# Ten RMS norms of a two-block kernel: root and reciprocal per token, spread by matmul

## The chip, the cores and the metric

The kernel runs on one core of a Trainium2 chip. The time is the device time of one execution in microseconds (us); lower is better. Three executions of the kernel before took 2296.09, 2298.45 and 2300.96 us, so the median is 2298.45.

## What is computed

The reference runs two transformer-like blocks, one behind the other, each of two layers, on 256 tokens of width 1024 in fp32. The first block has SwiGLU feed-forward parts, a state-space mixer and a pooling mixer, each behind a modulated RMS norm, and ends in a norm. The second has a projection, a recurrent mixer with sparse attention, an output projection and a norm on either side. The norms are what the change touches:

```python
def rmsnorm(x, g):
    y = x * lax.rsqrt(jnp.mean(x * x, axis=-1, keepdims=True) + EPS)
    return y * g
def modulate(x, g, shift, scale):
    return rmsnorm(x, g) * (1 + scale) + shift
```

## The kernel before

Activations lie transposed: channels on the 128 partitions in KB = 8 slices, tokens (T = 256) along the free dimension, so `x[:, k, :]` is 128 channels of all tokens. Weights stream from memory in chunks of 1 MB into three slots (`raw`). Each chunk is split into a high part (ScalarE, `hi`, line 1288) and a low part (VectorE, `lo`, line 1721), and each product is three matmuls (`mm3`, lines 630 to 632): high by high, high by low, low by high. Each engine has its own instruction list written by hand, and semaphores tie them together.

There are 13 norms (`NORMS`, line 92). One norm, in the order in which the data passes through the engines:

- `squares` (ScalarE, line 1301) squares the eight slices into `scratch`, each as soon as the part of `x` is ready.
- `norm` (TensorE, line 638) sums the squares over the channels: a 128x128 matrix of ones is the stationary operand, the slice of 256 tokens the moving one, eight matmuls accumulate. Every one of the 128 partitions of the bank then holds the same 256 sums.
- `root` (ScalarE, line 1306) takes the square root of 128x256 elements into `rms`.
- `recip` (VectorE, line 1728) takes the reciprocal of 128x256 elements into `rstd`.
- `apply` (VectorE, line 1742) multiplies each slice by the column scale and `rstd` (line 1747). ScalarE rounds it with the shift (`rounded`, line 1316) to the high part `u_hi`, VectorE forms the rest, `u_lo` (line 1752). The two steps of VectorE alternate. The final norm and the two norms behind the output projections have their own loops of scalings (lines 2174 and 2429).
- Then the products of the next stage begin. Where they are `first_products` (line 675) they go slice by slice as the slices become ready.

The other users of short operations: behind the recurrent mixer the kernel has a norm per head that is formed per token already. Line 1179 sums squares with the data as the stationary operand and one column of ones as the moving operand (16 matmuls); line 1599 takes the root and line 2317 the reciprocal of 128x16 elements; line 1186 spreads them with 16 matmuls, whose stationary operand is one column repeated 128 times and whose moving operand is the identity matrix. An fp32 matmul is recorded as two passes, each with a weight load.

TensorE's list has nothing between a norm's statistic and the products that need it. At "final" the norm is followed by a few small operations and by the squares of "pre0"; "post0" is followed by the additions to `x` and the squares of "pre1", slice by slice; "post1" by the transposes of the result (line 1276).

Of the kernel before, what the change touches and what calls it, by code (L numbers as in the profile page):

```python
# [30 lines left out]
ALU = mybir.AluOpType  # L31
ACT = mybir.ActivationFunctionType
AX = mybir.AxisListType

P = 128
T = 256
TT = T // P
D = 1024
KB = D // P
# [55 lines left out]
SPLIT_NORMS = [n for n in NORMS if n not in ("final", "post0", "post1")]  # L95
NSP = {name: i for i, name in enumerate(SPLIT_NORMS)}
SCALED = [n for n in NORMS if n != "final"]
NSC = {name: i for i, name in enumerate(SCALED)}
# [74 lines left out]
def two_block_kernel(nc, a, out):  # L173

    ctx = ExitStack()
    with ctx:
# [150 lines left out]
        def col(name):  # L327

            tile, at, n = ROWS[name]
            return cols[:, tile * P + at:tile * P + at + n]  # L330
# [6 lines left out]
        def make(*names):  # L337
            for name in names:
# [8 lines left out]
             "cols_turned", "cols_done", "x_turned", "x_done",  # L347
             "squares", "stat_done", "root_done", "recip_done", "scaled", "u_hi_done", "u_done",
             "silu_done", "mult_done", "h_hi_done", "h_done", "y_done",
# [277 lines left out]
        def _(pe):  # L627
# [10 lines left out]
            def norm(name, bk=3):  # L638
# [5 lines left out]
                m.then_inc(S["stat_done"], 1)  # L644

            def ada_sums(slots, loads, bk, by_half):

                for slot in slots:
                    pe.wait_ge(ada_in[slot], 16 * loads)
                for k in range(KB):  # L650
                    for blk in range(4):
                        strip = 32 * blk
                        at = 512 * (k % 4) + P * blk
                        w = (ada[slots[k // 4]][:, :, :].rearrange("p k n -> p (k n)")[:, at:at + P] if by_half else
                             ada[slots[blk // 2]][:, k, (blk % 2) * P:(blk % 2 + 1) * P])
                        m = pe.matmul(bank[bk][strip:strip + 32, 0:P], scv[:, k, :], w,  # L656
                                      start=k == 0, stop=k == KB - 1)
                    if k == KB // 2 - 1:
                        m.then_inc(S["ada_half"], 1)
                m.then_inc(S["ada_done"], 1)  # L660
# [174 lines left out]

            norm("lat_ssd")
            c0 = G["ssd_in"]
# [163 lines left out]

            norm("lat_f1")
            ffn(2)
            norm("l1_f0")
            ffn(3)


            norm("l1_pool")
            c = G["pool"]
# [12 lines left out]
            pe.wait_ge(S["pool_in"], 16)  # L1022
            pe.wait_ge(S["root_done"], N["l1_pool"] + 1)
            for g in range(len(WINDOWS)):
# [5 lines left out]
                m.then_inc(S["pool_done"], 1)  # L1030
            norm("l1_f1", 4)
            ffn(4)
            norm("final")

# [108 lines left out]
            for l in range(DEPTH):  # L1143
                norm(f"pre{l}")
                g = G[f"proj{l}"]
# [115 lines left out]
                for o in range(4):  # L1261
                    for kh in range(2):
# [6 lines left out]
                        out_chunk(G[f"out{l}"] + 2 * o + kh, o, kh, o % 3, fin_hi, fin_lo)  # L1269
                norm(f"post{l}")  # L1270

# [10 lines left out]
        def _(act):  # L1282
# [23 lines left out]
            def root(name, bk=3):  # L1306
                n = N[name]
                act.wait_ge(S["stat_done"], n + 1)
                nc.scalar.activation(rms[n % 2][:, :], bank[bk][:, 0:T], ACT.Sqrt, bias=EPS, scale=1.0 / D)\
                    .then_inc(S["root_done"], 1)  # L1310
# [222 lines left out]
            squares("l1_f1", x, after("pool"))  # L1533
            root("l1_f1", 4)
            rounded("l1_f1", u_hi, shifted(1, 2, 0))
# [173 lines left out]
        def _(ve):  # L1709
# [18 lines left out]
            def recip(name):  # L1728
                n = N[name]
                ve.wait_ge(S["root_done"], n + 1)  # L1730
                ve.reciprocal(rstd[n % 2][:, :], rms[n % 2][:, :]).then_inc(S["recip_done"], 1)  # L1731

# [9 lines left out]
            def apply(name, src, scale, shift, dst_hi, dst_lo):  # L1742

                ve.wait_ge(S["recip_done"], N[name] + 1)
                for k in range(KB + 1):
                    if k < KB:
                        ve.scalar_tensor_tensor(scratch[:, k, :], src[:, k, :], scale[:, k:k + 1],
                                                rstd[N[name] % 2][:, :], ALU.mult, ALU.mult).then_inc(S["scaled"], 1)
                    if k:
# [421 lines left out]
            recip("final")  # L2171
            ve.wait_ge(S["recip_done"], N["final"] + 1)
            for k in range(KB):
                ve.scalar_tensor_tensor(x[:, k, :], x[:, k, :], col("final_g")[:, k:k + 1], rstd[N["final"] % 2][:, :],
                                        ALU.mult, ALU.mult).then_inc(S["x_done"], 1)
# [63 lines left out]
            for l in range(DEPTH):  # L2239
# [185 lines left out]
                n = N[f"post{l}"]  # L2425
                ve.wait_ge(S["recip_done"], n + 1)
                for k in range(KB + 1):
                    if k < KB:
                        ve.scalar_tensor_tensor(scratch[:, k, :], y_out[:, k, :],
                                                col("post")[:, 8 * l + k:8 * l + k + 1], rstd[n % 2][:, :],  # L2430
                                                ALU.mult, ALU.mult).then_inc(S["scaled"], 1)
                    if k:
# [30 lines left out]
```

## Time and profile before

| | us |
|---|---|
| median of three runs | 2298.45 |
| lowest, highest | 2296.09, 2300.96 |
| profiled execution | 2299.87 |
| its span, first to last instruction | 2298.2 |
| TensorE busy | 2137.4 |
| VectorE busy | 1469.2 |
| ScalarE busy | 989.6 |
| mean granted TensorE clock, as a share of full speed | 0.941 |

In the rows below PE is TensorE's matmuls, PEld its weight loads, DVE is VectorE, ACT ScalarE, POOL GpSimdE. L643 is line 643 of the kernel. The granted clock is 1.00 at 2.4 GHz and 0.50 at 1.2 GHz. Busy time says little by itself: what counts is the chain of waits that ends last. In a timeline, rows of equal instructions in a run are merged: x16 with 3.62 is the time from the start of the first to the end of the sixteenth.

### The profile page before, as it was taken

What the parts mean: (1) busy time and instruction counts of PE and PEld (TensorE: products, weight loads), DVE (VectorE), ACT (ScalarE), POOL (GpSimd) and SP (SyncE); (2) the same over time, 40 slices, a digit from 0 to 9 for tenths busy, and PEclk for the clock granted to TensorE, in tenths of its full rate; (3) what the DMA queues carried; (4) which work ended last, traced back from release to release, by engine and by line L of the source; (5) the groups of instructions that cost most, each with busy time, mean ns of one, the idle gap of its engine ahead of it and who ended that gap; (6) DMA issues with size and microseconds to landing.
All of it is one profiled execution on the core that took longest, in us unless ns stands there. A gap on an engine that the chain in (4) does not pass through costs nothing.

```text
span 2298.2 us, 38375 instructions
## 1 busy us (share of the span) xinstructions
PE 2137.4 (93%) x16231; PEld 2017.5 (88%) x16231; DVE 1469.2 (64%) x1814; ACT 989.6 (43%) x1115; POOL 174.3 (8%) x153
## 2 busy tenths in 40 slices
PE   5999999989979899999999899899998989899887
PEld 4999999977749899999999899899997689899867
DVE  4547777788789957777545644547765444775543
ACT  3433455443325534334334433454445345444532
POOL 1000000000010000000000000003210000321000
PEclk9999999999988799999999999989998799899878
DMA  8678688733223357886655355535344044434401
GB/s 322 244 270 288 213 281 284 273 94 110 74 92 129 111 171 246 289 296 204 214 187 183 99 183 182 165 110 162 115 120 138 1 129 129 147 113 122 135 1 56
DMA packets 270792, 383.84 MB, mean 167 GB/s; under 512 B 8441, under 2 KB 230727, under 8 KB 270679
## 3 DMA queue, kind: packets, MB, share of 16 engines
q1 hardware_dynamic: 246983, 293.59, 39.5%
q0 software_dynamic: 22288, 85.02, 10.3%
q10 hardware_dynamic: 1408, 3.59, 0.4%
q8 instruction: 88, 1.44, 0.3%
q14 instruction: 25, 0.20, 0.0%
HBM read 381.06 MB, written 1.11 MB: 166 GB/s over the span
## 4 chain that ended last, share of the span: by engine, by line
PE 80%; DVE 13%; ACT 4%; issue 2%; DMA 0%; SPq 0%; DVEq 0%; ACTq 0%
PE bank L630 21%; PE bank L631 21%; PE bank L632 21%; PE bank L1057 3%; DVE w_hl L1721 2%; PE bank L643 2%; ACT w_hl L1288 1%; DVE e_long L2060 1%; DVE rstd L1731 1%; DVE e_long L2078 1%; PE bank L671 1%; DVE conv_acc L2009 1%; PE bank L1104 1%; PE bank L656 1%; PE bank L683 1%
## 5 line engine op out<-in xcount | busy, mean ns | idle before, releaser
L1721 DVE TENSOR_TENSOR w_hl<-raw,w_hl 128x2048 fp32r<-128x2048 f32 (+1 forms) x281 | 641.1, 2283 | 438.6 <-ACT w_hl L1288 438.3
L1288 ACT ACTIVATE w_hl<-raw 128x2048 fp32r<-128x2048 f32 (+1 forms) x281 | 531.9, 1893 | 220.8 <-PE bank L632 216.6
L630 PE MATMUL bank<-u_hl,w_hl 128*128 128x256 f32 x2080 | 596.5, 287 | 0.0
L631 PE MATMUL bank<-u_hl,w_hl 128*128 128x256 f32 x2080 | 592.6, 285 | 0.0
L632 PE MATMUL bank<-u_hl,w_hl 128*128 128x256 f32 x2080 | 592.2, 285 | 0.0
L630 PEld LDWEIGHTS bank<-u_hl,w_hl 128*128 128x128 f32 x2080 | 403.3, 194 | 10.1 <-issue 8.4
L631 PEld LDWEIGHTS bank<-u_hl,w_hl 128*128 128x128 f32 x2080 | 403.2, 194 | 0.0
L632 PEld LDWEIGHTS bank<-u_hl,w_hl 128*128 128x128 f32 x2080 | 403.1, 194 | 0.0
L630 PE MATMUL bank<-h_hi,w_hl 128*128 128x256 f32 x800 | 226.0, 282 | 2.3 <-DVE h_lo L1810 2.3
L631 PE MATMUL bank<-h_lo,w_hl 128*128 128x256 f32 x800 | 225.4, 282 | 0.0
L632 PE MATMUL bank<-h_hi,w_hl 128*128 128x256 f32 x800 | 225.2, 281 | 0.0
L630 PEld LDWEIGHTS bank<-h_hi,w_hl 128*128 128x128 f32 x800 | 150.8, 188 | 3.7 <-DVE h_lo L1810 2.5
L631 PEld LDWEIGHTS bank<-h_lo,w_hl 128*128 128x128 f32 x800 | 150.8, 189 | 0.0
L632 PEld LDWEIGHTS bank<-h_hi,w_hl 128*128 128x128 f32 x800 | 150.6, 188 | 0.0
L1786 DVE SCALAR_TENSOR_TENSOR ada_acc<-ada,silu_c,ada_acc 128x512 f32<-128x512 f32 x182 | 136.7, 751 | 5.8
L1336 ACT ACTIVATE h_hi<-h_full 128x512 fp32r<-128x512 f32 x50 | 31.6, 632 | 236.7 <-DVE h_full L1808 236.7
L630 PE MATMUL bank<-uc_hl,w_hl 128*128 128x256 f32 x336 | 97.2, 289 | 5.3 <-DVE w_hl L1721 5.3
L519 POOL DMA_DIRECT2D ada<-in_ada_w x64 | 48.0, 750 | 710.7 <-DVE ada_acc L1786 465.3
L1808 DVE TENSOR_TENSOR h_full<-h_silu,bank 128x512 f32<-128x512 f32 x55 | 37.8, 687 | 92.9 <-PE bank L632 92.9
L632 PE MATMUL bank<-uc_hl,w_hl 128*128 128x256 f32 x336 | 96.2, 286 | 0.0
L631 PE MATMUL bank<-uc_hl,w_hl 128*128 128x256 f32 x336 | 96.2, 286 | 0.0
L630 PE MATMUL bank<-w_hl,u_hl 128*128 128x256 f32 (+1 forms) x240 | 71.9, 300 | 16.5 <-DVE w_hl L1721 11.7
(373 smaller groups left out, 4106.7 us busy)
## 6 DMA issues: line engine op xcount, KB each, us to landing
ada<-in_ada_w POOLq DMA_DIRECT2D x72, 1024.0 KB, 6.9
raw<-in_w_in SPq DMA_DIRECT2D x60, 1024.0 KB, 5.2
raw<-in_ffn_w_gate SPq DMA_DIRECT2D x55, 1024.0 KB, 7.2
raw<-in_ffn_w_up SPq DMA_DIRECT2D x55, 1024.0 KB, 5.4
raw<-in_ffn_w_down SPq DMA_DIRECT2D x55, 1024.0 KB, 5.0
raw<-in_ssd_w_in SPq DMA_DIRECT2D x20, 1024.0 KB, 5.3
raw<-in_w_out SPq DMA_DIRECT2D x16, 1024.0 KB, 5.2
raw<-in_ssd_w_out SPq DMA_DIRECT2D x8, 1024.0 KB, 5.1
```

The lines of the kernel that those rows point to most:

```text
L519: pool.dma_start(ada[half][:, :, :].rearrange("p k n -> p (k n)").rearrange("p (k n) -> p k n", n=512), src).then_inc(ada_in[half], 16)
L630: pe.matmul(out_, wh, xh, start=start, stop=False, skip_group_check=True)
L631: pe.matmul(out_, wh, xl, start=False, stop=False, skip_group_check=True)
L632: return pe.matmul(out_, wl, xh, start=False, stop=stop, skip_group_check=True)
L643: m = pe.matmul(bank[bk][:, 0:T], ones[:, :], scratch[:, k, :], start=k == 0, stop=k == KB - 1)
L656: m = pe.matmul(bank[bk][strip:strip + 32, 0:P], scv[:, k, :], w, start=k == 0, stop=k == KB - 1)
L1057: m = pe.matmul(bank[un // 4][:, (un % 4) * P:(un % 4 + 1) * P], ka[:, h, t], qa[:, h, t], start=True, stop=True)
L1288: nc.scalar.activation(whi[slot][:, 0:n], raw[slot][:, 0:n], ACT.Copy).then_inc(S["hi_done"], 1)
L1336: nc.scalar.activation(to[:, :, :].rearrange("p k t -> p (k t)"), hf[:, :], ACT.Copy)\
L1721: ve.tensor_tensor(wlo[slot][:, 0:n], raw[slot][:, 0:n], whi[slot][:, 0:n].bitcast(F32), ALU.subtract)\
L1786: m = ve.scalar_tensor_tensor(ada_acc[:, :], w, scv[:, k, 0:1], ada_acc[:, :], ALU.mult, ALU.add)
L1808: ve.tensor_tensor(hf[:, :], hs[:, :], bank[1][:, :], ALU.mult).then_inc(S["mult_done"], 1)
```

## The change

Ten of the thirteen norms (all but ctx_f0, lat_f0 and ctx_ssd) get the form per token, through a table `BY_TOKEN` that names the PSUM bank of each.

- The statistic (`norm_by_token`) takes a slice's 128 tokens as the stationary operand and one column of ones as the moving one: two tiles by eight slices, 16 matmuls of one column, into two columns of the bank. Tokens then lie on the partitions, two columns of them.
- Root and reciprocal work on 128x2 elements.
- TensorE then waits for the reciprocal and spreads it: for each of the two tiles one matmul with the column repeated 128 times as the stationary operand and the identity as the moving one, into 256 further columns of the same bank.
- The scalings read the spread values from PSUM as their first operand, with the slice in SBUF as the second.
- In the pooling stage TensorE's wait for the root goes. The norm l1_f1 keeps bank 4, pre0 and pre1 use bank 2, the others bank 3.

```diff
+BY_TOKEN = {"lat_ssd": 3, "lat_f1": 3, "l1_f0": 3, "l1_pool": 3, "l1_f1": 4, "final": 3, "pre0": 2, "post0": 3,
+            "pre1": 2, "post1": 3}
+            def norm_by_token(name):
+
+                n, b = N[name], bank[BY_TOKEN[name]]
+                for k in range(KB):
+                    pe.wait_ge(S["squares"], KB * n + k + 1)
+                    for tile in range(TT):
+                        m = pe.matmul(b[:, tile:tile + 1], scratch[:, k, tile * P:(tile + 1) * P], ones[:, 0:1],
+                                      start=k == 0 and tile == 0, stop=k == KB - 1, skip_group_check=True)
+                m.then_inc(S["stat_done"], 1)
+                pe.wait_ge(S["recip_done"], n + 1)
+                for tile in range(TT):
+                    m = pe.matmul(b[:, T + tile * P:T + (tile + 1) * P],
+                                  rstd[n % 2][:, tile:tile + 1].to_broadcast([P, P]), ident, start=True, stop=True)
+                m.then_inc(S["rstd_spread"], 1)
...
-            norm("lat_ssd")
+            norm_by_token("lat_ssd")
...
-            pe.wait_ge(S["root_done"], N["l1_pool"] + 1)
...
-                nc.scalar.activation(rms[n % 2][:, :], bank[bk][:, 0:T], ACT.Sqrt, bias=EPS, scale=1.0 / D)\
+                c = slice(0, TT if name in BY_TOKEN else T)
+                nc.scalar.activation(rms[n % 2][:, c], bank[BY_TOKEN.get(name, bk)][:, c], ACT.Sqrt, bias=EPS, scale=1.0 / D)\
                     .then_inc(S["root_done"], 1)
...
-                ve.reciprocal(rstd[n % 2][:, :], rms[n % 2][:, :]).then_inc(S["recip_done"], 1)
+                c = slice(0, TT if name in BY_TOKEN else T)
+                ve.reciprocal(rstd[n % 2][:, c], rms[n % 2][:, c]).then_inc(S["recip_done"], 1)
+
+            def spread(name):
+                if name not in BY_TOKEN:
+                    ve.wait_ge(S["recip_done"], N[name] + 1)
+                    return rstd[N[name] % 2][:, :]
+                ve.wait_ge(S["rstd_spread"], NBT[name] + 1)
+                return bank[BY_TOKEN[name]][:, T:2 * T]
...
-                        ve.scalar_tensor_tensor(scratch[:, k, :], src[:, k, :], scale[:, k:k + 1],
-                                                rstd[N[name] % 2][:, :], ALU.mult, ALU.mult).then_inc(S["scaled"], 1)
+                        ve.scalar_tensor_tensor(scratch[:, k, :], r, scale[:, k:k + 1], src[:, k, :],
+                                                ALU.mult, ALU.mult).then_inc(S["scaled"], 1)
```

The other nine calls of `norm` and the two other loops of scalings change in the same way.

## Rows read from the trace of the kernel before

**Rows 1.** Page, busy us (share of the span) and instructions.

```profile
PE 2137.4 (93%) x16231; PEld 2017.5 (88%) x16231; DVE 1469.2 (64%) x1814; ACT 989.6 (43%) x1115; POOL 174.3 (8%) x153
```

**Rows 2.** Page, chain that ended last: shares by engine, then by line.

```profile
PE 80%; DVE 13%; ACT 4%; issue 2%; DMA 0%; SPq 0%; DVEq 0%; ACTq 0%
PE bank L630 21%; PE bank L631 21%; PE bank L632 21%; PE bank L1057 3%; DVE w_hl L1721 2%; PE bank L643 2%; ACT w_hl L1288 1%; DVE e_long L2060 1%; DVE rstd L1731 1%; DVE e_long L2078 1%; PE bank L671 1%; DVE conv_acc L2009 1%; PE bank L1104 1%; PE bank L656 1%; PE bank L683 1%
```

**Rows 3.** Waits of TensorE: us in total, times, longest us.

```profile
PE bank L683 <- ACT u_hl L1316: 17.3, 5, 3.5
```

**Rows 4.** Timeline at l1_f0: start us, us, instruction, count, [idle before <- releaser].

```profile
1060.20 3.62 PE L643 MATMUL bank<-scratch,ones 128*128 128x256 f32 x16
...
1063.85 0.38 ACT L1309 ACTIVATE rms<-bank 128x256 f32<-128x256 f32 x1 [2.00 <-PE bank L643]
1064.34 1.75 DVE L1731 RECIPROCAL rstd<-rms 128x256 f32<-128x256 f32 x1 [2.87 <-ACT rms L1309]
1066.12 0.88 DVE L1747 SCALAR_TENSOR_TENSOR scratch<-x,mod_scale,rstd 128x256 f32<-128x256 f32 x2
...
1067.30 0.55 PE L683 MATMUL bank<-u_hl,w_hl 128*128 128x256 f32 x1 [3.48 <-ACT u_hl L1316]
```

**Rows 5.** Lines 1731 and 1309: ns min/median/max, first and last start us, forms.

```profile
L1731 DVE RECIPROCAL rstd<-rms x13: 1753/1753/1754, 28.2 to 2281.7; 128x256 f32<-128x256 f32 x13
L1309 ACT ACTIVATE rms<-bank x13: 383/383/384, 27.7 to 2281.3; 128x256 f32<-128x256 f32 x13
```

**Rows 6.** Tile "small", short roots and reciprocals, same columns.

```profile
L2108 DVE RECIPROCAL small<-small x2: 167/180/192, 796.3 to 803.6; 128x6 f32<-128x6 f32 x1, 128x2 f32<-128x2 f32 x1
L1599 ACT ACTIVATE small<-bank x2: 183/184/184, 1730.8 to 2131.7; 128x16 f32<-128x16 f32 x2
```

**Rows 7.** Timeline of TensorE, four groups of narrow or 128-column passes.

```profile
1726.13 4.66 PE L1179 MATMUL bank<-ones,scratch 128*128 128x1 f32 x32
...
1738.55 3.73 PE L1186 MATMUL bank<-consts,small 128*128 128x128 f32 x32
...
2127.82 3.68 PE L1179 MATMUL bank<-ones,scratch 128*128 128x1 f32 x32
...
2289.47 3.68 PE L1276 MATMUL bank<-consts,x 128*128 128x128 f32 x16 [8.24 <-DVE x L2434]
```

**Rows 8.** Lines 1186, 1276 and 1860, columns as in rows 5.

```profile
L1186 PE MATMUL bank<-consts,small x64: 270/275/275, 1738.5 to 2142.1; 128*128 128x128 f32 x64
...
L1276 PE MATMUL bank<-consts,x x16: 421/421/478, 2289.5 to 2292.7; 128*128 128x128 f32 x16
...
L1860 DVE SCALAR_TENSOR_TENSOR x<-bank,gate,x x32: 475/476/485, 469.2 to 1484.2; 128x256 f32<-128x256 f32 x32
```

**Rows 9.** Timeline of TensorE at lat_ssd, pre0 and pre1.

```profile
471.25 3.62 PE L643 MATMUL bank<-scratch,ones 128*128 128x256 f32 x16
478.87 0.47 PE L630 MATMUL bank<-streams,w_hl 128*128 128x512 f32 x1 [4.00 <-DVE streams L1752]
...
1494.17 6.47 PE L643 MATMUL bank<-scratch,ones 128*128 128x256 f32 x16 [8.00 <-ACT scratch L1301]
...
1886.10 5.52 PE L643 MATMUL bank<-scratch,ones 128*128 128x256 f32 x16 [3.96 <-ACT scratch L1301]
```

**Rows 10.** Windows: from:to us, length, busy by engine (x started), PEclk, DMA share, GB/s.

```profile
479.20:482.60 3.40, 3.40 (x10) 2.62 (x9) 3.40 (x10) 2.27 (x5) 0.00 (x0) 0.50 0.00 0
1066.30:1073.10 6.80, 5.80 (x27) 5.83 (x28) 6.43 (x16) 4.48 (x9) 0.00 (x0) 0.50 0.00 1
1726.10:1728.50 2.40, 2.40 (x24) 2.40 (x23) 0.00 (x0) 2.17 (x2) 0.00 (x0) 1.00 0.00 0
1728.50:1730.80 2.30, 2.30 (x13) 2.30 (x13) 2.04 (x1) 1.51 (x2) 0.00 (x0) 0.50 0.00 0
2131.30:2134.60 3.30, 3.30 (x17) 3.30 (x17) 1.60 (x2) 1.89 (x3) 0.00 (x0) 0.50 0.15 16
2134.70:2138.00 3.30, 3.30 (x29) 3.30 (x29) 0.00 (x0) 0.00 (x0) 0.00 (x0) 1.00 0.94 281
```

More of the change, by code:

```diff
@@ L96 @@
 NSP = {name: i for i, name in enumerate(SPLIT_NORMS)}
+BY_TOKEN = {"lat_ssd": 3, "lat_f1": 3, "l1_f0": 3, "l1_pool": 3, "l1_f1": 4, "final": 3, "pre0": 2, "post0": 3,
+            "pre1": 2, "post1": 3}
+NBT = {name: i for i, name in enumerate(BY_TOKEN)}
 SCALED = [n for n in NORMS if n != "final"]
@@ L347, in two_block_kernel @@
              "cols_turned", "cols_done", "x_turned", "x_done",
-             "squares", "stat_done", "root_done", "recip_done", "scaled", "u_hi_done", "u_done",
+             "squares", "stat_done", "root_done", "recip_done", "rstd_spread", "scaled", "u_hi_done", "u_done",
              "silu_done", "mult_done", "h_hi_done", "h_done", "y_done",
@@ L1000, in _ @@
                     out_chunk(G["ssd_out"] + 2 * o + kh, o, kh, 5 + o % 3, g_hi, g_lo)
-            norm("lat_f1")
+            norm_by_token("lat_f1")
             ffn(2)
-            norm("l1_f0")
+            norm_by_token("l1_f0")
             ffn(3)
-            norm("l1_pool")
+            norm_by_token("l1_pool")
             c = G["pool"]
@@ L1030, in _ @@
                 m.then_inc(S["pool_done"], 1)
-            norm("l1_f1", 4)
+            norm_by_token("l1_f1")
             ffn(4)
-            norm("final")
+            norm_by_token("final")
             def level(l, i):
@@ L1143, in _ @@
             for l in range(DEPTH):
-                norm(f"pre{l}")
+                norm_by_token(f"pre{l}")
                 g = G[f"proj{l}"]
@@ L1269, in _ @@
                         out_chunk(G[f"out{l}"] + 2 * o + kh, o, kh, o % 3, fin_hi, fin_lo)
-                norm(f"post{l}")
+                norm_by_token(f"post{l}")
             pe.wait_ge(S["x_done"], XD["out1"])
@@ L1533, in _ @@
             squares("l1_f1", x, after("pool"))
-            root("l1_f1", 4)
+            root("l1_f1")
             rounded("l1_f1", u_hi, shifted(1, 2, 0))
@@ L1742, in apply @@
             def apply(name, src, scale, shift, dst_hi, dst_lo):
-                ve.wait_ge(S["recip_done"], N[name] + 1)
+                r = spread(name)
                 for k in range(KB + 1):
                     if k < KB:
-                        ve.scalar_tensor_tensor(scratch[:, k, :], src[:, k, :], scale[:, k:k + 1],
-                                                rstd[N[name] % 2][:, :], ALU.mult, ALU.mult).then_inc(S["scaled"], 1)
+                        ve.scalar_tensor_tensor(scratch[:, k, :], r, scale[:, k:k + 1], src[:, k, :],
+                                                ALU.mult, ALU.mult).then_inc(S["scaled"], 1)
                     if k:
@@ L2171, in _ @@
             recip("final")
-            ve.wait_ge(S["recip_done"], N["final"] + 1)
+            r = spread("final")
             for k in range(KB):
-                ve.scalar_tensor_tensor(x[:, k, :], x[:, k, :], col("final_g")[:, k:k + 1], rstd[N["final"] % 2][:, :],
+                ve.scalar_tensor_tensor(x[:, k, :], r, col("final_g")[:, k:k + 1], x[:, k, :],
                                         ALU.mult, ALU.mult).then_inc(S["x_done"], 1)
@@ L2425, in _ @@
                 n = N[f"post{l}"]
-                ve.wait_ge(S["recip_done"], n + 1)
+                r = spread(f"post{l}")
                 for k in range(KB + 1):
                     if k < KB:
-                        ve.scalar_tensor_tensor(scratch[:, k, :], y_out[:, k, :],
-                                                col("post")[:, 8 * l + k:8 * l + k + 1], rstd[n % 2][:, :],
-                                                ALU.mult, ALU.mult).then_inc(S["scaled"], 1)
+                        ve.scalar_tensor_tensor(scratch[:, k, :], r, col("post")[:, 8 * l + k:8 * l + k + 1],
+                                                y_out[:, k, :], ALU.mult, ALU.mult).then_inc(S["scaled"], 1)
                     if k:
```

## The prediction

> **What bounds the kernel now.** I read the page first: its span and its busy shares. TensorE is busy for 93% of the span [rows 1]. The chain that ended last says the same by engine: 80% of the span is TensorE's and 13% VectorE's, and line 1731, the reciprocal of the norms, has 1% of it [rows 2]. So the kernel is bound by its matmuls, and the reciprocal can only matter where TensorE stands still for it. That is read from the list of what TensorE waited for: five times it waited for the first rounded slice after a norm, 17.3 us in all, 3.5 us the longest [rows 3]. The timeline of one such place (norm l1_f0) shows the whole chain [rows 4]: sixteen passes of the ones matmul end at 1063.82; ScalarE's root starts at 1063.85 and takes 0.38; the reciprocal starts at 1064.34 and takes 1.75; the first scaling starts at 1066.12; TensorE resumes at 1067.30. From the last pass of the statistic to the first scaling are 2.31 us, and nothing else runs on TensorE. The chain looks alike at all ten norms that the change touches, since root and reciprocal take the same time everywhere [rows 5]; all ten lie on the path. So the question has two parts: how much shorter the chain becomes, and what happens to TensorE's clock around it.
>
> **The chain, at TensorE's full clock.** Per norm:
> - Root: 0.383 us [rows 5] becomes 0.183, the time of the root on 128x16 [rows 6], so -0.20.
> - Reciprocal: 1.753 [rows 5] becomes about 0.17, the lower time of the reciprocals on 6 and 2 columns [rows 6], so -1.58.
> - Spread, new: from the reciprocal's end to TensorE's first pass I take 0.14, an estimate from the gap of 0.11 between root and reciprocal [rows 4]; then four passes (two matmuls, each fp32 matmul being two passes in this trace). The 32 passes of the spreading that the kernel has already, of the same 128x128 form, took 3.73 [rows 7] with 0.275 for one [rows 8]: spacing (3.73 - 0.275)/31 = 0.111, so four take 3 x 0.111 + 0.275 = 0.61. To VectorE about 0.08. With the gaps around root and reciprocal the new chain is 0.04 + 0.18 + 0.08 + 0.17 + 0.14 + 0.61 + 0.08 = 1.30 us against 2.31: -1.01.
> - Statistic: sixteen passes of 256 columns took 3.62 [rows 4]; now there are 32 passes (8 slices, 2 tiles, 2 passes), with the slice as the stationary operand and one moving column. The kernel has just such a group of 32 at line 1179, and at full clock it took 3.68 [rows 7]: +0.06. The squares are done before these passes at most norms, so this lies on the path.
> - The scaling reads the spread value from PSUM. The same operation with PSUM as its first operand takes 476 ns [rows 8]; today's first two scalings take 880 together [rows 4], the second starting some 0.4 behind the first, so 480 for one: nothing, 0.02 either way per norm at most.
> Together -0.95 per norm, -9.5 us for ten. TensorE's new wait for the reciprocal holds back only the spread and the products behind it in its queue, and these wait for the scaling anyway; VectorE waits for the spread instead of its own reciprocal. No DMA moves. The wait of the pool stage on the root, which goes, had long been met. These three cost nothing.
>
> A rule on the price of the narrow passes: the Trainium skill (TensorE: Matmul & The Clock Gate, section "LDWEIGHTS (loading the stationary operand)") puts a weight load at its columns divided by 1.2 in nanoseconds, with no other price at the lower clock, an estimate of 107 ns for 128 columns. At the full clock the row agrees, 3.68 us for 32 passes, or 114 ns. By that rule the low clock would cost the narrow statistic nothing, and the sum below would be 3.9 us lower; the first of the two groups of 32, 4.66 us, speaks against it.
>
> **The clock.** This is where the saving may go. The wide statistic of before counts as work: the clock stayed at 2.4 GHz through it, and fell only 2.2 to 4.3 us after TensorE had gone still, in eight falls (for l1_f0 at 1066.3, 2.5 us after its last pass [rows 4, 10]; for lat_ssd at 479.2, 4.3 us after it [rows 9, 10]). The narrow passes do not seem to. Both groups of 32 with one moving column stood behind dense matmuls, with no gap, and the granted clock fell both times: 1.00 until 1728.5, then 0.50, 2.4 us into the first; and 0.50 right behind the second [rows 10]. In the first group the low clock lengthened the group to 4.66, in the second to nothing (3.68) [rows 7]. So in the changed kernel TensorE's dense work ends, for the clock, before the statistic and not behind it:
> - Statistic: mean of the two groups, +0.49 for each of the eight norms that follow work at full clock (lat_ssd, lat_f1, l1_f0, l1_pool, l1_f1, final, post0, post1): +3.9. Ends: 0 and +7.8.
> - Spread: it comes some 4.3 us behind the start of the statistic, so nearly always at 1.2 GHz. Sixteen passes of this form at the low clock took 3.68 [rows 7] with 0.421 for one [rows 8], spacing 0.217, so four take 1.07 instead of 0.61: +0.46 each, +3.7 for eight. Ends: 0 and +3.7.
> - pre0 and pre1 follow another norm closely, and already begin low. Their wide statistics took 6.47 and 5.52 [rows 9], and in both the clock rose midway; 32 narrow passes at the low clock's spacing of 0.217 take 6.9, and the clock will not rise. That is +0.4 and +1.4, less 0.06 each that is counted above, and +0.46 each for the spread: +2.6. Ends: 0 (they start at 2.4 GHz by chance) and +2.6.
> - Restart: after seven norms the products begin slow or soon slow. Where the clock had fallen before the first product it was low for some 5.6 us after it (four norms; 1067.30 to 1073.1 at l1_f0); where it fell at or behind the first product, only 3.4 to 4.1 (three norms; at lat_ssd the first product started at 478.87 and the clock was low from 479.2 to 482.6) [rows 4, 9, 10]. Now it will have fallen before all of them, so these three lose up to 1.8 us more of full clock. A microsecond at the low clock is worth 1 - 17/29 = 0.41 us (passes in 3.3 us at either level [rows 10]). That is up to +2.2; but an earlier fall may also meet its rise earlier, so I take half, +1.1. Ends: -2 and +2.2.
> The sum: -9.5 + 3.9 + 3.7 + 2.6 + 1.1 = **+1.8 us**. The profiled execution took 2299.87 around its span of 2298.2, so it would take 2301.7; it lay 1.4 above the median of three runs, 2298.45, so I forecast **2300.2 us** for the median: no change that can be measured. About 0.2% (4.6 us) is what a measurement of this kernel can tell from no change, since its three runs lie 4.9 us apart.
>
> **Rivals.**
> - The chain counts and the clock doesn't follow the narrow passes (they keep it up, and the fall comes as late as before): -9.5, with part of the spread at low clock +0 to +3, so 2289 to 2292. For it: the chain's numbers are sure, and the rows show only two such groups, one of which lost nothing. Against it: the clock fell behind both.
> - The clock never falls, as TensorE's two gaps in the chain are now about 0.6 and 1.3 us instead of one of 3.5. Then also the low stretches after seven norms go, some 4.8 us each: 7 x 4.8 x 0.41 = 13.8 more, about 2275. The Trainium skill (same page, section "Why this matters for your kernels") names idle gaps between bursts of matmuls as what drops the clock; by that rule alone this rival would win. Against it stand the two narrow groups, which fell with no gap at all [rows 10].
> - Slower: the clock falls early in every statistic. The place is the 32 passes; the price is 0.98 in each of eight groups instead of the mean 0.49 (+3.9), and restarts that all stay low as long as the longest of before, 5.9 us instead of the mean 4.8, 7 x 1.1 x 0.41 = +3.2, less the 1.1 that is in the sum. That gives +1.8 + 3.9 + 2.1 = +7.8, 2306.2. It decides from where the fall comes less than some 3 us after the dense work in most norms; the trace has falls from 2.2 us on.
> - The change doesn't do what it says: the form of 2 columns isn't faster than a fixed cost. Then root and reciprocal would stay near 0.25 as at 16 columns, which is within 0.1 us per norm of the sum.
>
> **How the numbers follow.** Forecast case (the clock eats what the chain gives) 0.62; chain gain alone 0.18; clock stays up 0.04; slower 0.12; the rest, 0.04, on either side. The range takes in the chain-gain case and the slower one and leaves out the clock that stays up: 2289.5 to 2306.5. The forecast's own range is 2296 to 2304. A few runs of the forecast case pass the bounds: faster by over 0.2% 0.23, within 0.62, slower 0.15.
>
> **What would show it.** Each step has its line in the profile after: root about 0.18 us and reciprocal about 0.17, ten times each, while three of each stay at 0.38 and 1.75; 32 passes per statistic taking 3.7 to 4.7 us behind dense work and near 6.9 at pre0 and pre1; four passes of the spread about 1.07 us; the granted clock at 0.50 before the first product everywhere. From the end of the statistic to the first scaling I expect 1.8 us, not 2.3 and not 1.3. If the clock is at 1.00 when the spread runs, or the norms still end 0.9 us sooner each counted from the last dense matmul, the forecast is wrong on the fast side; if the products behind the norms run slow for much over 5.6 us, it is wrong on the slow side.

## The result and the profile after

The changed kernel took 2293.61 us, the median of 20 runs, where the kernel before took 2299.51 beside it: ratio 0.9974, 95% interval 0.9968 to 0.998, so 5.9 us faster. The forecast of 2300.2 us, no change that can be measured, was wrong: the change is measurable and on the side to which I had given 0.23. The time lies inside the range of 2289.5 to 2306.5.

The page after, busy time and the chain that ended last, answers to [rows 1, 2]:

```profile
PE 2149.7 (94%) x16431; PEld 2036.0 (89%) x16431; DVE 1453.7 (63%) x1814; ACT 987.6 (43%) x1115; POOL 174.3 (8%) x153
PE 80%; DVE 13%; ACT 4%; issue 2%; DMA 0%; SPq 0%; DVEq 0%; ACTq 0%
```

TensorE has 200 passes more and 12.3 us more of busy time, VectorE 15.5 us less. The span is 2291.3, at a mean granted clock of 0.937 (before 0.941): the kernel is faster with more low clock. The waits of TensorE after, columns as in [rows 3]:

```profile
PE bank L655 <- ACT scratch L1318: 7.5, 2, 5.8
PE bank L701 <- ACT u_hl L1334: 6.0, 5, 1.2
...
PE bank L660 <- DVE rstd L1750: 5.0, 10, 0.5
```

The pause of 3.5 us before the first product has become two, 0.5 before the spread and 1.2 behind it. Root, reciprocal and spread by tile, columns as in [rows 5]:

```profile
L1327 ACT ACTIVATE rms<-bank x13: 172/173/384, 28.6 to 2274.9; 128x2 f32<-128x2 f32 x10, 128x256 f32<-128x256 f32 x3
...
L660 PE MATMUL bank<-consts,rstd x40: 275/421/583, 476.5 to 2276.2; 128*128 128x128 f32 x40
...
L1750 DVE RECIPROCAL rstd<-rms x13: 165/166/1754, 29.1 to 2275.2; 128x2 f32<-128x2 f32 x10, 128x256 f32<-128x256 f32 x3
```

The small root takes 0.173 and the small reciprocal 0.166. The timeline at l1_f0 answers to [rows 4], and under it stands TensorE at pre0, for [rows 9]:

```profile
1057.85 4.04 PE L655 MATMUL bank<-ones,scratch 128*128 128x1 f32 x32
...
1061.93 0.17 ACT L1327 ACTIVATE rms<-bank 128x2 f32<-128x2 f32 x1 [2.43 <-PE bank L655]
1062.20 0.17 DVE L1750 RECIPROCAL rstd<-rms 128x2 f32<-128x2 f32 x1 [3.08 <-ACT rms L1327]
...
1062.42 1.22 PE L660 MATMUL bank<-consts,rstd 128*128 128x128 f32 x4 [0.53 <-DVE rstd L1750]
1063.68 0.88 DVE L1773 SCALAR_TENSOR_TENSOR scratch<-bank,mod_scale,x 128x256 f32<-128x256 f32 x2 [1.31 <-PE bank L660]
...
1064.85 0.55 PE L701 MATMUL bank<-u_hl,w_hl 128*128 128x256 f32 x1 [1.21 <-ACT u_hl L1334]
...
1488.13 6.96 PE L655 MATMUL bank<-ones,scratch 128*128 128x1 f32 x32 [5.76 <-ACT scratch L1318]
1495.62 1.22 PE L660 MATMUL bank<-consts,rstd 128*128 128x128 f32 x4 [0.53 <-DVE rstd L1750]
```

At l1_f0 the statistic takes 4.04, the spread 1.22, and from the statistic's end (1061.89) to the first scaling are 1.79 us. The windows at this norm, columns as in [rows 10]:

```profile
1057.80:1071.20 13.40, 11.66 (x80) 11.31 (x80) 8.05 (x22) 6.93 (x15) 0.00 (x0) 0.75 0.24 81
1060.90:1067.70 6.80, 5.06 (x23) 4.71 (x23) 4.00 (x11) 2.57 (x6) 0.00 (x0) 0.50 0.01 2
```

The clock falls at 1060.9, inside the statistic and 3.1 us after its start. That is the mechanism forecast, and in all three traces of the changed kernel the clock is at 0.50 before each of the ten norms' next product; yet the kernel is 5.9 us faster. To see where the time went I cut each trace of either kernel at the same instructions: from the start of each of the ten statistics to the next product (norms), the first 110 passes behind seven norms (60 at two of them; restarts), and all the rest (stages). Four profiles of before and three of the changed kernel give, as means in us (again, before2, before3, before4 and after3 are copies, reported below):

| | before | changed | difference |
|---|---|---|---|
| before the first of the ten | 471.6 | 471.9 | +0.2 |
| norms | 87.4 | 84.9 | -2.5 |
| restarts | 102.3 | 103.6 | +1.3 |
| stages and tail | 1635.6 | 1631.6 | -4.0 |
| span | 2297.0 | 2292.0 | -5.0 |

Two thirds of the stages' 4.0 us are in one stage, proj0, the products and the attention between pre0 and post0 (358.3 against 355.6 us without its restart), and 1.6 in SSD, the state-space mixer between lat_ssd and lat_f1 (358.0 against 356.5); the stage behind pre1 gives 0.4 back. The change touches no instruction of these stages. The experiments had two questions: what do the narrow passes cost, and whose are the 4 us?

### The profile page after: what moved, and what is told of

It reads as the page before. It is cut to its first block, busy times and chain, and to the rows that moved or that the text cites. A ratio compares the mean times of both kernels' runs of the same rounds, so it can differ in the third digit from the quotient of the medians.

```text
span 2291.3 us, 38775 instructions
## 1 busy us (share of the span) xinstructions
PE 2149.7 (94%) x16431; PEld 2036.0 (89%) x16431; DVE 1453.7 (63%) x1814; ACT 987.6 (43%) x1115; POOL 174.3 (8%) x153
## 4 chain that ended last, share of the span: by engine, by line
PE 80%; DVE 13%; ACT 4%; issue 2%; DMA 0%; SPq 0%; DVEq 0%; ACTq 0%
PE bank L633 21%; PE bank L634 21%; PE bank L635 21%; PE bank L1074 3%; DVE w_hl L1739 2%; PE bank L655 2%; ACT w_hl L1305 1%; DVE e_long L2086 1%; DVE e_long L2104 1%; PE bank L689 1%; DVE conv_acc L2035 1%; PE bank L1121 1%; PE bank L674 1%; PE bank L701 1%; DVE e_short L2089 1%
```

## The experiments

**Copies.** The changed kernel and the kernel before, unchanged, for the spread between executions.

> The changed kernel once more, for a second trace of the same code. The first trace (span 2291.3) has the clock falling 2.4 to 5.4 us after the start of the statistic in eight norms, and the chain at 1.28 us at full clock, 1.79 at the low one. Theory A (the chain gives about 1.0 us per norm, and where the clock falls against the norm is chance that differs between executions): root, reciprocal and chain repeat to 0.02 us, and the fall after the statistic's start lands anywhere from 2 to 5.5 us, so other norms lose than in the first trace; the time stays within 2288 to 2298. Theory B (the clock falls at fixed places, set by the kernel's own work): the same norms keep or lose the same clock.

> The kernel before once more, for a second trace. Theory A (clock against norm is chance): the wide statistic keeps 3.62 us in the norms behind dense work, the gap behind it 3.48 us, and the lengths of low clock after the first products are other ones than 3.4 to 5.9 at the same norms, with about the same mean of 4.8. Theory B (fixed places): the same lengths at the same norms.

> The kernel before, a third trace. Split into norms (statistic to first product), restarts (first product to about 15 us behind it) and the rest, the two traces of before have 87.3, 99.4 to 103.3 and 1627.6 to 1628.0 us, the two of the changed kernel 84.1 to 85.3, 101.9 to 104.8 and 1619.8 to 1624.3. Theory A (in the rest of the kernel only the position of the clock's falls against the work differs, by chance): some trace of before shows a rest of 1620 to 1625 too. Theory C (the change itself makes the rest 4 to 8 us shorter): before's rest stays at 1627 to 1629.

> The kernel before, a fourth trace, with the same two expectations as before3: a rest of 1620 to 1625 in some trace if the difference is chance, 1627 to 1629 in each if it comes from the change.

> The changed kernel, a third trace. Norms 84 to 86 us, restarts 101 to 105. Rest: anywhere from 1620 to 1629 by theory A, 1619 to 1624.5 by theory C.

Again: 2292.72, ratio 0.9972 (0.9962 to 0.9982). The copies of before had spans of 2295.1, 2297.8 and 2296.9, and after3 one of 2293.6. The 5.9 us are real. The four traces of before have proj0 at 358.1 to 358.5, the three of the changed kernel at 354.8 to 356.8. Of the two expectations neither holds whole. The stages without the tail behind post1 took 1626.1 to 1628.0 us in the four traces of before, so none came down to the 1620 to 1625 that chance alone would have shown; but the changed kernel spreads from 1620 to 1625 itself. The places of the falls are nearly fixed for one kernel and move a little between its executions. One trace stands out: SSD took 355.5 and 355.7 in two traces of the changed kernel and 358.2 in the third (after3), in which the norm ahead of it, lat_ssd, took 7.11 instead of 6.60 and the first product started at 478.03 instead of 478.89 and 479.02. The same instructions take some 2.6 us more behind a start that differs by 0.9 to 1.0.

**Statistic with 128 moving columns (wide_ones).** The one moving column becomes 128 equal ones; the root reads one column of each tile.

```diff
-                        m = pe.matmul(b[:, tile:tile + 1], scratch[:, k, tile * P:(tile + 1) * P], ones[:, 0:1],
+                        m = pe.matmul(b[:, tile * P:(tile + 1) * P], scratch[:, k, tile * P:(tile + 1) * P], ones[:, :],
```

> The statistic of the ten norms takes 128 columns of ones as the moving operand instead of one; all else as in the changed kernel. The passes should take as long at full clock (the 128-column fp32 passes of the spread came every 0.111 us, the one-column ones every 0.113). Theory A (one-column passes let the clock fall, and this eats part of what the chain gives): the clock stays at 2.4 GHz through every statistic and spread, each chain behind it takes 1.3 us, pre0 and pre1 lose their 7 us statistics, and the kernel is 4 to 10 us faster than the changed kernel (10 to 16 faster than before). Rival (the clock does not depend on how wide the passes are): within 1.5 us of the changed kernel.

2281.32 us, ratio 0.9916 (0.9902 to 0.9929): 11.4 us less than the changed kernel run beside it, a little more than the 4 to 10 expected. Timeline and a window at l1_f0:

```profile
1058.07 3.74 PE L655 MATMUL bank<-ones,scratch 128*128 128x128 f32 x32
1062.34 0.71 PE L660 MATMUL bank<-consts,rstd 128*128 128x128 f32 x4 [0.53 <-DVE rstd L1753]
1064.26 0.36 PE L701 MATMUL bank<-u_hl,w_hl 128*128 128x256 f32 x1 [1.21 <-ACT u_hl L1337]
...
1057.80:1071.20 13.40, 11.66 (x95) 11.21 (x94) 8.28 (x22) 7.75 (x15) 0.00 (x0) 1.00 0.26 86
```

The pauses of 0.53 and 1.21 are the changed kernel's, and the clock does not fall: 95 passes instead of 80 in the same 13.4 us. It is so at the other norms too: in the three traces of the changed kernel the clock falls at each of the eight norms behind dense work, 2.1 to 5.4 us after the statistic's start; in wide_ones at four of them (lat_f1, l1_pool, final, post1), 6.2 to 8.9 us after it, and never before the spread has ended. So the early fall is due to the narrow passes, not to the pauses. By the split above (spans 2281.0 against 2292.0) the norms give 7.0 us and the restarts 8.5, and 4.8 are lost in the stages: at the norms and just behind them the narrow passes cost 15.5 us. The 128 columns cost 0.11 us per statistic (3.74 against 3.63).

The Trainium skill (TensorE: Matmul & The Clock Gate, section "Why this matters for your kernels") names pauses between bursts of matmuls as what lowers the clock. At this norm the trace says otherwise: in the changed kernel it falls at l1_f0 while TensorE is busy, and with the same pauses and wide passes it does not.

**Long root and reciprocal again (wide_root).** wide_ones with root and reciprocal on 128x256.

```diff
-                c = slice(0, TT if name in BY_TOKEN else T)
+                c = slice(0, T)
```

> As wide_ones, but root and reciprocal again on 128x256 elements, each row holding its two values 128 times: this takes the short root and reciprocal away and keeps statistic and spread as they are there. Theory A (the chain is on the path with its whole length): 10 x (0.20 + 1.58) = 17.8 us slower than wide_ones, and 2 to 8 more for the clock, which falls more often in the longer gap; so slower than before by some 5 to 10 us. Rival (a good part of the chain is hidden behind other work): less than 10 us slower than wide_ones.

2304.03 us, ratio 1.0016 (1.0007 to 1.0025), 22.7 more than wide_ones. At l1_f0:

```profile
1062.04 0.38 ACT L1327 ACTIVATE rms<-bank 128x256 f32<-128x256 f32 x1 [2.13 <-PE bank L655]
1062.52 1.75 DVE L1750 RECIPROCAL rstd<-rms 128x256 f32<-128x256 f32 x1 [2.99 <-ACT rms L1327]
...
1064.33 0.71 PE L660 MATMUL bank<-consts,rstd 128*128 128x128 f32 x4 [2.33 <-DVE rstd L1750]
```

The short forms are worth 1.80 us per norm (0.20 and 1.58, and 0.02 in gaps), 18 of the 22.7. For the rest the clock is the likely cause: the pause before the spread is 2.33 instead of 0.53, the clock falls at all eight norms behind dense work instead of four (here at 1066.9), and by the split the restarts take 5.6 us more and the norms 2.6 beyond the chain. The stages took 7 us less than in wide_ones, again with no instruction changed.

**The short chain alone (short).** Before, with root and reciprocal of the ten norms on 128x2, the wide statistic and no spread.

```diff
-                ve.reciprocal(rstd[n % 2][:, :], rms[n % 2][:, :]).then_inc(S["recip_done"], 1)
+                c = T if name in ("ctx_f0", "lat_f0", "ctx_ssd") else TT
+                ve.reciprocal(rstd[n % 2][:, 0:c], rms[n % 2][:, 0:c]).then_inc(S["recip_done"], 1)
...
+                return t[:, :] if name in ("ctx_f0", "lat_f0", "ctx_ssd") else t[:, 0:1].to_broadcast([P, T])
```

> The kernel before, whose ten norms take root and reciprocal on 128x2 elements only, with the statistic on 256 moving columns left as it was and with no spread: every scaling reads one column of the reciprocal as a broadcast. Left out: the factor per token of the ten norms, all tokens get the factor of the first one. So it has the short chain without narrow passes. A (my theory: the chain's shortening is as I costed it; the narrow statistic, the spread and the clock take part of it back): root -0.20 and reciprocal -1.58, so 0.53 us from the statistic's end to the first scaling instead of 2.31, 17.8 us less for ten norms, and TensorE's pause shrinks from about 3.5 us to 1.7, so that the clock stays at 1.00 in some norms and another 5 to 10 us go: 2272 to 2282, ratio 0.988 to 0.992. B (the stage times behind a norm, not the chain, carry the change of the changed kernel; a shorter chain is mostly given back at the restart): 2288 to 2293, ratio 0.995 to 0.997.

2272.37 us, ratio 0.988 (0.9855 to 0.9905). Timelines at l1_f0:

```profile
1056.03 3.62 PE L643 MATMUL bank<-scratch,ones 128*128 128x256 f32 x16
...
1059.95 0.17 DVE L1733 RECIPROCAL rstd<-rms 128x2 f32<-128x2 f32 x1 [2.65 <-ACT rms L1310]
1060.15 0.88 DVE L1753 SCALAR_TENSOR_TENSOR scratch<-x,mod_scale,rstd 128x256 f32<-128x256 f32 x2
```

From the statistic's end to the scaling are 0.50 us instead of 2.31. Against before the norms give 17.3 us and the restarts 9.3, as the clock no longer falls at lat_ssd, lat_f1, l1_f0 and l1_f1, nor behind pre0 and pre1; stages and tail are unchanged in sum (1635.7 against 1635.6). This is what the short forms are worth if nothing is paid for getting the tokens onto the partitions and back. The changed kernel's norms and restarts together stand 25 us above it: narrow statistic, spread and clock take nearly all of it.

**A push (shift_a, shift_b, shift_c, and shift_a2 timed).** The kernel before with one useless reciprocal in the chain of one norm: 1.75 us at pre0 (shift_a, shift_a2), 0.75 at pre0 (shift_b), 1.75 at lat_ssd (shift_c).

```diff
+                if name == "pre0":
+                    ve.reciprocal(rstd[(n + 1) % 2][:, 0:256], rms[n % 2][:, 0:256]).then_inc(S["dve_step"], 1)
+                    step()
                 ve.reciprocal(rstd[n % 2][:, :], rms[n % 2][:, :]).then_inc(S["recip_done"], 1)
```

> The kernel before with one more reciprocal on 128x256 elements, 1.75 us, in the chain of norm pre0 alone; everything else as it was. It asks why the 235 us of matmuls between pre0's restart and post0 differ by 1.5 to 3.3 us between before and the changed kernel although their instructions are the same (means 358.3 and 355.6 us, spread within one kernel under 2). P (position: the falls of TensorE's clock land at other instructions once the start is shifted): the stage between pre0 and post0 changes by over 0.6 us, and the 32 passes with one moving column in it, 4.65 to 4.69 us in four traces of before, take another time (down to 3.7). C (the stage doesn't depend on its start): it stays at 358.3 within 0.3, the 32 passes at 4.65 to 4.69, and the span grows by 1.7 us and no more at this place.

> As the kernel with 1.75 us more in pre0, but with a reciprocal on 128x96 elements, some 0.7 us by the ratio of columns, about the size of the shift that the changed kernel has here. P: the 32 passes with one moving column of the first proj stage leave 4.65 to 4.69 us, by another amount than with 1.75, and the stage moves by over 0.6 us. C: they stay at 4.65 to 4.69 and the stage at 358.3 within 0.3; only 0.7 us more in pre0.

> The kernel before with one more reciprocal of 1.75 us at norm lat_ssd instead. P: the SSD stage between lat_ssd's restart and lat_f1 leaves its 358.0 us (357.8 to 358.4 in four traces of before), by over 0.6 us. C: it stays there within 0.3 and lat_f1 starts 1.75 us later.

> The kernel before with one more reciprocal of 1.75 us at norm pre0, timed. P (position: it moves the falls of the clock behind it): the stage between pre0's restart and post0 again 354.4 against 358.3 us, and the kernel takes no more time than before though it has 1.75 us more work on the path: 2297 to 2301 with before at 2300, ratio 0.998 to 1.000. C (no effect of position): ratio 1.0005 to 1.001, 1.7 us more.

Stages without their restarts, and the time at the low clock (0.50) in each, in us, from the traces:

| kernel | SSD | low clock in SSD | proj0 | low clock in proj0 |
|---|---|---|---|---|
| before, four traces | 357.8 to 358.4 | 64.9 to 68.3 | 358.1 to 358.5 | 61.4 |
| shift_a, shift_a2 (push at pre0) | 358.4, 358.4 | 64.9, 64.9 | 354.4, 354.4 | 47.8, 47.8 |
| shift_b (smaller push at pre0) | 358.8 | 64.9 | 354.8 | 51.2 |
| shift_c (push at lat_ssd) | 355.7 | 68.3 | 355.0 | 51.2 |
| changed, three traces | 355.5, 355.7, 358.2 | 64.9, 68.3, 64.9 | 356.8, 354.8, 355.3 | 54.6, 51.2, 51.2 |
| short | 357.9 | 64.9 | 359.2 | 54.6 |

Every push made proj0 3 to 4 us shorter, and the one ahead of SSD made SSD 2.4 shorter too, with no instruction of the stage changed; 10.2 us less of low clock at 0.41 each are 4.2. But the length of the low clock alone does not set the time of a stage. SSD became shorter with no less of it, and in short proj0 has 6.8 us less than in before and takes 0.9 more. What counts is which work the low stretches cover. Laid over before pass by pass, SSD of shift_c gains 2.1 us by 538, where before is low from 527.0 to 533.8 and shift_c, on the same scale, from 517.8 and from 528.1 for 3.4 each. The 32 one-column passes of proj0 moved as the position theory had it: 3.63 us in shift_a, 4.82 in shift_b, 4.66 in before. Timed, the kernel before with 1.75 us of useless work on its path took 2294.88 us, ratio 0.9977 (0.9968 to 0.9986): 5.4 us **faster** than without it, below the 2297 to 2301 expected, and by as much as the changed kernel within the intervals. The mean granted clock of its eleven executions has a median of 0.945, that of the 21 of before beside it 0.942. The traces show less of the gain: shift_a and shift_a2 have spans of 2294.6 and 2297.9, against 2295.1 to 2298.2 of before (the traced execution of shift_a2 was the slowest of its eleven). In both the stages took 5.2 to 5.5 us less than the mean of before, and norms and restarts 3.7 to 4.3 more. Most of what the stages gained is one fall. The same place of the attention, TensorE's timeline and the window 1820.7 to 1830.9, first in before:

```profile
1820.08 1.78 PE L1094 MATMUL bank<-consts,p_tile 128*128 128x128 f32 x8 [1.85 <-DVE p_tile L2345]
1822.43 1.97 PE L1094 MATMUL bank<-consts,p_tile 128*128 128x128 f32 x8 [0.57 <-DVE p_tile L2345]
1825.27 2.04 PE L1104 MATMUL bank<-pt_keys,v_sel_win 128*128 128x512 f32 x2 [0.88 <-DVE pt_keys L2356]
...
1820.70:1830.90 10.20, 8.72 (x22) 5.48 (x22) 3.69 (x8) 1.82 (x3) 0.00 (x0) 0.50 0.01 2
```

and in shift_b, where the same instructions come 1.6 us later:

```profile
1821.70 1.32 PE L1094 MATMUL bank<-consts,p_tile 128*128 128x128 f32 x8 [1.86 <-DVE p_tile L2348]
1824.05 1.32 PE L1094 MATMUL bank<-consts,p_tile 128*128 128x128 f32 x8 [1.03 <-DVE p_tile L2348]
1826.24 1.10 PE L1104 MATMUL bank<-pt_keys,v_sel_win 128*128 128x512 f32 x2 [0.88 <-DVE pt_keys L2359]
...
1820.70:1830.90 10.20, 7.22 (x30) 4.44 (x31) 6.38 (x11) 3.21 (x7) 0.00 (x0) 1.00 0.01 2
```

In before the clock falls at 1820.7, behind a wait of 1.85 us for VectorE, and stays at 0.50 for 10.2 us. Behind the same wait, 1.86, it does not fall in shift_b. 10.2 us at 0.41 are 4.2, and proj0 differs by 3.5. All four traces of before have the fall at this instruction, and none of the four with a push has it. Laid over before pass by pass from the end of the restart, shift_b and shift_c never differ from it by more than 0.22 us up to this fall, and behind it they are 3.5 to 3.7 ahead: in these two the gain of the stage is this fall. The changed kernel has it too, 10.2 us long in one trace and 6.8 in two; its proj0 is shorter mainly because an earlier low stretch of the attention, 20.5 us in before (from 1769.5), is broken into two of 6.8 and 10.2 in the changed kernel, which gives 1.2 us there. So the push and the change shorten the stage by different falls. The span of shift_b is no shorter (2299.9), as the stage behind pre1 became 2.5 to 4 us longer (370.3 against 366.3 to 367.9): a push can lose as well as win.

**The same push in the changed kernel (after_shift).** The reciprocal of 1.75 us at pre0, now in the changed kernel.

> The changed kernel with one more reciprocal of 1.75 us at norm pre0 (on values that are not used). P: it already has the proj0 stage at its short length, 355.6 us as a mean of three, so the push gives it nothing or takes the gain away: 355 to 359 us, and the time is 1.7 to 4 us longer than the changed kernel's, 2295 to 2298, ratio 0.998 to 0.9995. C (the change itself shortens the stage, whatever its position): 355.6 within 0.6 and exactly 1.7 more, ratio 0.998.

2296.2 us, ratio 0.9986 (0.9977 to 0.9995), where the changed kernel had 0.9974 (0.9968 to 0.998). So what made before 5.4 us faster made the changed kernel some 3 us slower, about the 1.75 us of work and a little. proj0 took 354.9 against a mean of 355.6, so it had almost no gain left to take, which either theory would allow; the stage behind pre1 took 370.7, where the three traces of the changed kernel have 365.9 to 368.9. Side by side, each kernel with the push: 2294.88 before, 2296.2 changed, intervals overlapping. With the push the change gives no gain that can be measured.

**Filling the pauses (wide_fill).** wide_ones with matmuls whose result nobody reads, two before TensorE's wait for the reciprocal and four behind the spread.

```diff
+                for _ in range(2):
+                    pe.matmul(bank[5][:, 0:P], ident, ident, start=True, stop=True)
                 pe.wait_ge(S["recip_done"], n + 1)
...
+                for _ in range(4):
+                    pe.matmul(bank[5][:, 0:P], ident, ident, start=True, stop=True)
```

> As wide_ones (128 columns of ones), and TensorE runs matmuls of no use while it waits in the chain: two of the identity with itself behind the statistic, four behind the spread, into bank 5. This takes away what is left of the clock's falls at the norms. Theory A (the low clock at the restarts is what is left to gain): the clock stays at 2.4 GHz through lat_ssd, lat_f1, l1_f0, l1_pool and l1_f1, the restarts are 1 to 3 us shorter in all than in wide_ones, so 2278 to 2281 us. Rival (the useless work delays the spread or the products, being in front of them in the queue): each norm 0.2 to 0.5 us longer, 2283 to 2286 us.

2278.07 us, ratio 0.9896 (0.988 to 0.9913). The norms take what they took in wide_ones (77.7 against 77.9), the restarts 3.1 us less, and the clock does not fall at lat_ssd, lat_f1, l1_f0, l1_pool and l1_f1, as expected. The intervals of wide_fill and wide_ones overlap, so the gain in time is likely and not shown.

**The head norms too (wide_all).** wide_fill, with 128 moving columns in the two groups of one-column passes that the kernel had already [rows 7].

```diff
-                            m = pe.matmul(bank[7][:, un:un + 1], scratch[:, h, tile * P:(tile + 1) * P], ones[:, 0:1],
+                            m = pe.matmul(bank[7][:, un:un + P], scratch[:, h, tile * P:(tile + 1) * P], ones[:, :],
```

> The kernel with wide statistics (128 moving columns of ones) and with filling matmuls around the spread, and in addition the group of 32 one-column passes that each proj stage has for its head norms written with 128 moving columns too. A (passes with one moving column let the clock fall wherever they stand, and 128 columns don't): the two groups take 3.7 to 3.8 us and the clock stays at 1.00 through them; 1 to 2 us less than without this edit, 2276 to 2277, ratio 0.9885 to 0.9895. C (the clock falls there for another reason): the groups take over 4.5 us at one of the two places or the clock is at 0.50 behind them, and the time stays at 2278 within 0.7.

2273.47 us, ratio 0.9888 (0.9864 to 0.9912). Timeline of the first such group in wide_fill:

```profile
1711.51 4.88 PE L1200 MATMUL bank<-ones,scratch 128*128 128x1 f32 x32
```

and in wide_all:

```profile
1709.11 3.74 PE L1200 MATMUL bank<-ones,scratch 128*128 128x128 f32 x32
```

The low stretch behind this group is gone, and proj0 takes 351.8 instead of 354.7. By ratio wide_all is not told from wide_fill; the medians differ by 4.6, more than the 1 to 2 I expected, and part of that may be position again. Both are faster than before and changed; wide_all, 1.1% below before, is the best kernel of this study.

## Why the prediction was wrong

**The part at the norms.** Its terms, beside what the three profiles of the changed kernel show, in us:

| term | predicted | measured | from |
|---|---|---|---|
| chain, ten norms | -9.5 | -10.2 | 1.28 against 2.31 at full clock, 1.21 against 2.24 at three norms |
| statistic at low clock, eight norms | +3.9 | +1.9 | excess over 3.63: 1.6, 2.3, 1.8 |
| spread at low clock, eight norms | +3.7 | +3.1 | 0.51 each, in 5, 6 and 7 of the eight |
| pre0 and pre1 | +2.6 | +3.0 | statistics 6.96 and 6.99, spreads 1.22 |
| restarts | +1.1 | +1.3 | first passes behind seven norms |
| stages between the norms | 0 | -4.0 | all else |

- Chain: root 0.173, reciprocal 0.166 and the spread 0.055 us behind the reciprocal where I had estimated 0.14. Four passes took 0.71 where I had 0.61, since the last matmul's end comes later than the spacing said. 1.28 for 1.30.
- Statistic: the mean of two groups, +0.49, was too much. In the eight norms the fall came 2.1 to 5.4 us after the statistic's start, and only where it came before 3.6 us did it lengthen the passes. The measured mean is 0.24. Two groups were too few: one of them held an early fall, 2.4 us after its start, and falls at 3.0 us or less came in 6 of the 24 norms of three traces.
- Spread: the lower clock costs 0.51, not 0.46, but does not reach all of them. "Clock at 0.50 before the first product everywhere" held; "when the spread runs" did not, in three, two and one of eight norms.
- From the statistic's end to the first scaling I expected 1.8 and "not 1.3"; it is 1.79 at the low clock and 1.28 where the spread still ran at the full one.
- pre0, pre1 and the restarts came as worked out.
- The weight-load rule (the Trainium skill, TensorE: Matmul & The Clock Gate, section "LDWEIGHTS (loading the stationary operand)") comes near at the full clock, an estimate of 107 ns against 3.63 us for 32 passes or 113 ns each, and not at the low one, 6.96 us or 217 ns. The forecast had gone by the row of 4.66 us and not by the rule.

Together these give -0.9 where I had +1.8: a chain 0.7 better, the statistic 2.0 and the spread 0.6 smaller, the others 0.6 larger. That alone is within 0.2% of no change.

**The step that failed** is a term that the sum lacks. It took the clock's answer to end with the restarts and set everything behind them to nothing, without a row for it. There, -4.0 us were found, 4.0 of the 5.0 by which the spans differ. Besides, the statistic at the low clock was sized too high, 3.9 for 1.9. The cause of the 4.0 is shown in kind: the falls of the clock in the stages land at other places when the stage starts a microsecond sooner or later, and one such fall is worth up to 4 us; the kernel before stood where proj0 has more low clock, 61.4 us, than in any other kernel of the table. It is not shown fall by fall for the whole 4.0: in short the same stage takes 359.2 with 54.6 of it. Pushed by 1.75 us of useless work, the kernel before gained as much as the change gave. No row ahead of the result could show this, as one trace shows one position; but the fall at 1820.7 was in that trace, and a term for it of 4 us on either side belonged in the range and in the chances. That the time still lies inside the stated range is luck as far as the stages go: the range was drawn from the norms alone. What decides whether the clock falls behind a wait of 1.85 us is open: I tried pushes at two norms only, and no experiment set the phase of a fall by itself.

**The rivals.** That the clock doesn't follow the narrow passes came nearest in time, 2289 to 2292 against 2293.6, and for a wrong reason: wide_ones shows that it follows them, at a price of 11 us (15.5 at norms and restarts, less what the stages lost). That the clock never falls is refuted for the changed kernel; in wide_fill and wide_all it falls at two norms only (final, post1), and their 2278 and 2273 stand about the 2275 worked out for it. The slower case did not come, as the fall came 3.0 us or less behind the dense work in 6 norms of 24, not in most. That the change doesn't do what it says fell with the 0.166 us of the reciprocal.

## What to carry to other kernels

Where TensorE's clock is in play, short passes with one moving column behind dense work are not cheap though their time looks it: give them 128 moving columns (here that cost 0.11 us per 32 passes and brought 11 us in all), and try filling short pauses. Before a gain of 0.3% is put down to a change, push both kernels by a microsecond of useless work at one or two places; if the push moves the time as much as the change, the gain may be one of position and gone with the next edit. And a forecast of a small change needs a term for the clock in the stages that the change does not touch.

## What the runs showed of the hardware

- 1.75 us of added work on the path made a 2300 us program 5.4 us faster (ratio 0.9977, 0.9968 to 0.9986), with a fall of TensorE's clock gone over 300 us behind the added work.
- The places of the falls are no noise: in all four traces of before the clock fell at the same instructions of proj0, for 61.4 us in all. Nor is the total at the low clock what counts: proj0 took 359.2 us with 54.6 of it in short, and 358.1 to 358.5 with 61.4 in before.
- The clock can fall while TensorE is busy with one-column passes without a pause (1060.9, inside a statistic from 1057.85 to 1061.89), and stay up across pauses of 0.53 and 1.21 us when the passes around them have 128 columns.
- At the low clock 32 one-column passes took 6.96 us, at the full one 3.63; four passes of 128 columns 1.22 and 0.71.
